# Transposes of normalised tiles and attention shares by DMA, eight rotating PSUM banks, and recurrence buffers laid out anew

### What is the reference?

```python
def layer_norm(x, g, b):
    mu = jnp.mean(x, axis=-1, keepdims=True)
    var = jnp.mean(jnp.square(x - mu), axis=-1, keepdims=True)
    return (x - mu) * lax.rsqrt(var + 1e-5) * g + b

def hybrid_mixer(x, ...):
    proj = x @ w_in                                  # 2048 -> pool 1024 | lru 1024 | gate 1024
    y_pool = multiscale_pool(u_pool, w_pool, b_pool, pool_scale)
    h = rg_lru(causal_depthwise_conv(u_lru, conv_w, conv_b), w_a, b_a, w_x, b_x, lam)
    return jnp.concatenate([y_pool, h * jax.nn.gelu(u_gate)], axis=-1) @ w_out

def memory_cross_attention(x, mem, w_q, w_k, w_v, w_o):   # 4 heads of 512, 256 memory tokens
    p = jax.nn.softmax(q @ k.T * 512 ** -0.5, axis=-1)
    return (p @ v) @ w_o

def reference(x, mem, ...):                          # DEPTH = 1, ALPHA = 2 ** 0.25
    x = layer_norm(ALPHA * x + hybrid_mixer(x, ...), ln1_g, ln1_b)
    x = layer_norm(ALPHA * x + memory_cross_attention(x, mem, ...), ln2_g, ln2_b)
    return layer_norm(ALPHA * x + jnp.square(jax.nn.relu(x @ w_ff1)) @ w_ff2, ln3_g, ln3_b)
```

### What was edited?

The transposes of TensorE, their PSUM copies on ScalarE and the identity are gone. SyncE instead issues one transposing DMA for each half of a norm tile and one for each tile of shares, bf16 from SBUF to SBUF, 80 in all. The next cast into B0 or B1 waits for the transfer that read it. The column groups rotate over all eight banks. The recurrence buffers are placed anew in A, and the eight x tiles are mapped to other parts of A, so that the first ones fall on buffers that come free early; their loads start after the last convolution, and the load of tile t waits until tile t - 2 has landed. Parts of the diff that only declare semaphores or stubs are left out.

```diff
         def xft(t):
-            return A[:, 2048 * t:2048 * (t + 1)]
+
+            r = (4, 5, 6, 7, 2, 0, 1, 3)[t]
+            return A[:, 2048 * r:2048 * (r + 1)]
 
 
...
-        OU, OXC, OTA, OTI, OA, OUP, OQ, OR = 0, 2080, 4128, 6176, 8224, 10272, 12352, 13392
+        OXC, OTA, OTI, OA, OU, OUP, OQ, OR = 0, 2048, 4096, 6144, 8192, 10272, 12352, 13392
...
             def next_bank():
-                b = turn[0] % 6
+                b = turn[0] % 8
                 turn[0] += 1
                 return b
-
-            def turn_bank():
-                turn[1] += 1
-                return 6 + turn[1] % 2
 
...
-            def turn_norm(li, p, t):
-
-                for h in range(2):
-                    b = turn_bank()
-                    take(b)
-                    e.wait_ge(*a_cast.at(li, p, t, h))
-                    if li == 0 and p == 0 and t == 0 and h == 0:
-                        e.wait_ge(*g_id.at("id"))
-                    for c in range(8):
-                        ins = e.transpose(bank_b(b)[:, c * 128:(c + 1) * 128], Bq[h][:, c * 128:(c + 1) * 128],
-                                          ident[:, :])
-                    ins.then_inc(*m_tr.up(li, p, t, h))
-                    BANKS["tr", li, p, t, h] = b
-                    hold(b, 1, a_xT, li, p, t, h)
-
-            def turn_p(p, t):
-                b = turn_bank()
-                take(b)
-                e.wait_ge(*v_p.at(p, t))
-                for c in range(8):
-                    ins = e.transpose(bank_b(b)[:, c * 128:(c + 1) * 128], pv(t)[:, c * 128:(c + 1) * 128],
-                                      ident[:, :])
-                ins.then_inc(*m_pt.up(p, t))
-                BANKS["pt", p, t] = b
-                hold(b, 1, a_pt, p, t)
-
             def project_out(p):
 
                 order = lagged_order()
+                while turn[0] % 8:
+                    turn[0] += 1
                 e.wait_ge(*v_y.at(G0[p] + NSTEP[p] - 2))
...
-                    if cb == 3 and t in (2, 3, 4, 6, 7):
-                        turn_norm(0, p, (2, 3, 4, 6, 7).index(t))
...
             def scores(p, hp, t):
                 if t == 0:
                     ring_wait(("m", p, hp, 0))
                     ring_wait(("m", p, hp, 1))
                 if hp == 0:
-                    e.wait_ge(*a_xT.at(0, p, t, 1))
+                    e.wait_ge(*d_tr[0].at(0, p, t))
+                    e.wait_ge(*d_tr[1].at(0, p, t))
                 cols(lambda k: Xv[:, k, t * 128:(t + 1) * 128], [("m", p, hp, 0), ("m", p, hp, 1)], 8,
                      m_s1, ("s", p, hp, t), a_e, (p, t, 2 * hp + 1))
 
             def attention(p):
                 scores(p, 0, 0)
-                turn_norm(0, p, 5)
                 scores(p, 0, 1)
                 for t in range(8):
                     if t + 2 < 8:
                         scores(p, 0, t + 2)
-                    if t == 1:
-                        turn_norm(0, p, 6)
                     scores(p, 1, t)
-                    if t == 2:
-                        turn_norm(0, p, 7)
-                    if t >= 2:
-                        turn_p(p, t - 2)
-                turn_p(p, 6)
-                turn_p(p, 7)
                 for half, t in B_ORDER:
                     if half == 0:
-                        e.wait_ge(*a_pt.at(p, t))
+                        e.wait_ge(*d_pt[t % 2].at(p, t))
                     for cb in (2 * half, 2 * half + 1):
                         if t == 0:
                             ring_wait(("vo", p, cb))
                         cols(lambda k: PT[:, k, t * 128:(t + 1) * 128], [("vo", p, cb)], 8,
                              m_o, ("o", p, cb, t), v_res, (1, p, cb, t))
-                    if half == 1 and t in (2, 3, 5):
-                        turn_norm(1, p, (2, 3, 5).index(t))
...
             def mlp(p):
-                turn_norm(1, p, 3)
-                e.wait_ge(*a_xT.at(1, p, 3, 1))
+                for h in range(2):
+                    e.wait_ge(*d_tr[h].at(1, p, 3))
 
                 for half in range(2):
                     for c in range(12):
                         if half == 0 and c % 2 == 0:
                             ring_wait(("ff1", p, 0, c // 2))
                         if half == 1 and c == 0:
-                            e.wait_ge(*a_xT.at(1, p, 7, 1))
+                            e.wait_ge(*d_tr[0].at(1, p, 7))
+                            e.wait_ge(*d_tr[1].at(1, p, 7))
                         b = next_bank()
                         take(b)
                         up_group(p, 0, c, half, b)
                         BANKS["ff1", p, 0, c, half] = b
                         hold(b, 1, a_h, p, 0, c, half)
-                        if half == 0 and c in (2, 4, 7, 9):
-                            turn_norm(1, p, 4 + (2, 4, 7, 9).index(c))
...
+                if g == 24:
+                    for t in (4, 6, 7):
+                        e.wait_ge(*d_ot[t].at(0))
...
-                if g == 25:
-                    for t in range(2, 6):
-                        e.wait_ge(*d_ot[t].at(0))
...
                 e.wait_ge(*v_n.at(li, p, t))
                 for h in range(2):
                     if t > 0:
-                        e.wait_ge(*m_tr.at(li, p, t - 1, h))
-                    elif h == 0:
-                        e.wait_ge(*(m_tr.at(0, p, 7, 1) if li else m_ga.at("x", G0[p] + NSTEP[p] - 1)))
+                        e.wait_ge(*d_tr[h].at(li, p, t - 1))
+                    elif li:
+                        e.wait_ge(*d_tr[h].at(0, p, 7))
+                    else:
+                        e.wait_ge(*m_ga.at("x", G0[p] + NSTEP[p] - 1))
                     act(Bq[h][:, :], xft(t)[:, h * 1024:(h + 1) * 1024], AF.Copy).then_inc(*a_cast.up(li, p, t, h))
-
-            def xT_out(li, p, t):
-                if t == 0 and li == 0 and p == 0:
-                    for n in range(2):
-                        e.wait_ge(*d_stg[n].at(30 + n))
-                if t == 0 and li == 1:
-                    e.wait_ge(*m_s1.at(p, 1, 7))
-                for h in range(2):
-                    e.wait_ge(*m_tr.at(li, p, t, h))
-                    act(Xv[:, 8 * h:8 * h + 8, t * 128:(t + 1) * 128],
-                        bank_b(BANKS["tr", li, p, t, h]).rearrange("p (c t) -> p c t", c=8), AF.Copy).then_inc(
-                            *a_xT.up(li, p, t, h))
...
-                rstd(0, p, 0)
-                cast(0, p, 0)
-                for t in range(6):
-                    rstd(0, p, t + 1)
-                    xT_out(0, p, t)
-                    cast(0, p, t + 1)
+                for t in range(7):
+                    rstd(0, p, t)
+                    cast(0, p, t)
                 exps(p, 0)
                 rstd(0, p, 7)
-                xT_out(0, p, 6)
                 cast(0, p, 7)
-                exps(p, 1)
-                exps(p, 2)
-                xT_out(0, p, 7)
-                pt_out(p, 0)
-                for t in range(3, 8):
+                for t in range(1, 8):
                     exps(p, t)
-                    pt_out(p, t - 2)
-                pt_out(p, 6)
-                pt_out(p, 7)
-                rstd(1, p, 0)
-                cast(1, p, 0)
-                for t in range(3):
-                    rstd(1, p, t + 1)
-                    xT_out(1, p, t)
-                    cast(1, p, t + 1)
-                xT_out(1, p, 3)
...
-                    e.wait_ge(*m_pt.at(p, t - 2))
+                    e.wait_ge(*d_pt[t % 2].at(p, t - 2))
...
+            def turn_tile(li, p, t):
+
+                for h in range(2):
+                    e.wait_ge(*a_cast.at(li, p, t, h))
+                    e.dma_start_transpose(out=Xv[:, 8 * h:8 * h + 8, t * 128:(t + 1) * 128],
+                                          in_=Bq[h][:, :]).then_inc(*d_tr[h].up(li, p, t, by=16))
+
...
-                e.wait_ge(*v_y.at(G0[p] + NSTEP[p] - 1))
+
+                e.wait_ge(*v_conv.at("cast", G0[p] + NSTEP[p] - 1))
                 for t in range(8):
-                    if t == 5:
+                    if t == 1:
                         e.wait_ge(*v_mix.at(p, 7))
+                    if t == 4:
+                        e.wait_ge(*v_y.at(G0[p] + NSTEP[p] - 1))
+                    if t >= 2:
+                        e.wait_ge(*d_xt[t - 2].at(p))
                     e.dma_start(out=xft(t), in_=xtok[p * T + t * 128:p * T + (t + 1) * 128, :]).then_inc(
                         *d_xt[t].up(p, by=16))
-                    if t == 5:
+                    if t == 4:
                         e.wait_ge(*m_pu.at(p, 7))
                         e.wait_ge(*m_pool.at(p, 7))
                         load_gb(0, p)
-                e.wait_ge(*v_n.at(0, p, 7))
+
+                e.wait_ge(*m_out.at(p, *lagged_order()[0]))
+                if p == 0:
+                    for n in range(2):
+                        e.wait_ge(*d_stg[n].at(30 + n))
+                for t in range(8):
+                    turn_tile(0, p, t)
                 load_gb(1, p)
```

(70 more changed lines are left out.)

### What did one profiled run look like?

How to read it: one execution, slowest core, us unless ns; L and a number is a source line. 1 busy time by engine, 2 the same in 40 slices (tenths; PEclk the granted TensorE clock), 3 DMA queues, 4 the chain that set the end, 5 groups by cost and what they waited for, 6 DMA issues and landing times.

```text
span 3043.2 us, 35543 instructions; the slowest of 8 cores (3029.6 to 3043.2 us)
## 1 busy us (share of the span) xinstructions
PE 2892.3 (95%) x14144; PEld 1358.1 (45%) x14144; DVE 1075.4 (35%) x1335; ACT 881.6 (29%) x1106; POOL 176.5 (6%) x268
## 2 busy tenths in 40 slices
PE   5788998899899999999999999998999999999997
PEld 2454544344444444444444444444444444444443
DVE  3755367275801101001005587658301001011025
ACT  2666455043430120120120165143510210210213
POOL 1000000000000000000000000000000000000005
PEclk8999999899999999999999999999999999999998
DMA  9999887923353443443446644523444533434432
GB/s 157 160 167 153 140 140 134 240 84 84 57 114 71 83 79 70 83 76 63 90 84 143 155 82 97 155 96 72 90 84 77 91 72 68 89 70 80 82 61 111
DMA packets 49234, 311.77 MB, mean 102 GB/s; under 512 B 7088, under 2 KB 8368, under 8 KB 13488
## 3 DMA queue, kind: packets, MB, share of 16 engines
q0 software_dynamic: 38112, 254.89, 47.0%
q1 hardware_dynamic: 10960, 54.61, 5.0%
HBM read 522.40 MB, written 25.17 MB: 180 GB/s over the span
## 4 chain that ended last, share of the span: by engine, by line
PE 85%; DMA 8%; DVE 3%; issue 2%; ACT 1%; POOL 0%; POOLq 0%; DVEq 0%; ACTq 0%; SPq 0%
PE pd L607 40%; PE pd L721 29%; PE pd L454 13%; DMA RG<-wall 6%; DVE A L1013 2%; DMA A<-xtok 1%; PE pd L502 1%; DMA v_s<-X 1%; PE pd L650 1%; PE pd L521 1%; PE pd L516 1%; PE pd L622 1%; ACT H L780 0%; ACT A L780 0%; ACT X L780 0%
## 5 line engine op out<-in xcount | busy, mean ns | idle before, releaser
L607 PE MATMUL pd<-RG,H 128*128 128x512 bf16 x5440 | 1185.8, 380 | 20.2 <-DVE A L1013 20.2
L721 PE MATMUL pd<-X,RG 128*128 128x512 bf16 x4096 | 886.7, 379 | 3.9 <-ACT X L780 3.9
L607 PEld LDWEIGHTS pd<-RG,H 128*128 128x128 bf16 x5440 | 532.9, 98 | 664.9 <-issue 32.0
L721 PEld LDWEIGHTS pd<-X,RG 128*128 128x128 bf16 x4096 | 400.3, 98 | 485.1 <-issue 4.2
L1016 DVE TENSOR_TENSOR A<-A,pd 128x512 f32<-128x512 f32 x192 | 131.7, 686 | 1093.9 <-PE pd L607 1093.9
L780 ACT ACTIVATE pd<-pd 128x1024 f32<-128x1024 f32 (+1 forms) x152 | 132.7, 873 | 1239.2 <-PE pd L721 1239.2
L1013 DVE SCALAR_TENSOR_TENSOR A<-A,pd 128x512 f32<-128x512 f32 x192 | 130.7, 681 | 457.2 <-PE pd L607 377.1
L1252 POOL DMA_DIRECT2D RG<-wall x208 | 110.2, 532 | 2540.7 <-PE pd L607 1029.8
L454 PE MATMUL pd<-X,RG 128*128 128x512 bf16 x1024 | 227.5, 383 | 4.0 <-DMA RG<-wall 3.5
L780 ACT ACTIVATE H<-pd 128x1024 bf16<-128x1024 f32 (+2 forms) x184 | 167.9, 912 | 37.1 <-PE pd L454 21.0
L454 PE MATMUL pd<-RG 128*128 128x512 bf16 x768 | 170.3, 382 | 7.4 <-DMA RG<-wall 6.1
(11 more groups left out here) (88 smaller groups left out, 1348.4 us busy)
## 6 DMA issues: line engine op xcount, KB each, us to landing
RG<-wall POOLq DMA_DIRECT2D x208, 1024.0 KB, 10.5
A<-xtok SPq DMA_DIRECT2D x16, 1024.0 KB, 31.8
RG<-lnp SPq DMA_DIRECT2D x12, 1024.0 KB, 7.8
RG<-m_s POOLq DMA_DIRECT2D x8, 1024.0 KB, 6.9
RG<-v_s POOLq DMA_DIRECT2D x8, 1024.0 KB, 7.6
out_tok<-A SPq DMA_DIRECT2D x8, 1024.0 KB, 4.0
out_tok<-A SPq DMA_DIRECT2D x16, 512.0 KB, 2.6
H<-xpk POOLq DMA_DIRECT2D x4, 1024.0 KB, 25.3
```

Source lines behind the costliest of these rows:

```text
L607: ins = e.matmul(bank(b), lhsT=lhs(n), rhs=rhs, start=(n == 0), stop=(n == nk_each * len(blocks) - 1))
L721: ins = e.matmul(bank(b), lhsT=s[:, k * 256 + o:k * 256 + o + 128], rhs=Xv[:, k, half * 512:(half + 1) * 512], start=(k == 0), stop=(k == ...
```

### How fast was the old version?

| | before |
|---|---|
| time, median of 3 runs | 3044.78 us (3043.73 to 3046.4) |
| profiled execution | 3044.71 us, span 3043.2 us on core 3 |
| spans of the 8 cores | 3029.6 to 3043.2 us |
| mean granted TensorE clock, core 3 | 0.980 |
| TensorE matmul busy | 2892.3 us, 95% |
| TensorE weight load busy | 1358.1 us, 45% |
| VectorE busy | 1075.4 us, 35% |
| ScalarE busy | 881.6 us, 29% |
| chain that ended last | TensorE 85%, DMA 8%, VectorE 3%, issue 2%, ScalarE 1% |

### Faster or slower?

The kernel now needs 0.75% less time.

The changed kernel takes 0.9925 of the time of the kernel before (95% interval 0.9905 to 0.9945), which is 22.8 us off 3045 us. The forecast was 52 us, so the direction was right and the size was off by more than half. Times and ratios leave out executions in which the cores of a die ran at a clearly lower granted clock; on the chip of the first four experiments six of the 13 that are counted for the kernel before still had a core at 0.970 to 0.973, so the ratios there come out some 0.002 too low, and its time there is given as 3045.7 us, the median of the other seven.

What follows compares the result with a forecast made beforehand. TensorE, busy for 95% of the span, was taken to set the end almost everywhere. Transposes 45, their waits 11 and bank waits 8, less 12 for new waits, gave 52 us off 3044.8, or 2993 us, range 2965 to 3050.

Steps and rivals of the forecast that it cites:

- The gain on TensorE: In TensorE's queue: the 640 transposes, 45.1 us busy, and the waits directly ahead of them, 11.1 us, all leave.
- The x tiles and eight banks: TensorE's 20.2 us wait for VectorE to free a bank: earlier first x tile and eight banks save 8 us.
- A normal transposing transfer: Norm tiles: a 256 KB half takes 5 us, from 2.6 us of a 512 KB store, doubled for small pieces and contention.
- The new waits: Norm stages, the second being tight: casts and transfers before the MLP starts cost 6 us in each pass, 12 in the sum.
- The strongest way to a slower kernel: Second norm: 10 us a half, 20 us a tile, costs 74 us more each pass, giving 3129 us; slower overall 0.21.

Runs made afterwards that it cites:

- the first four experiments: Changed kernel with light weight loads, 2994.68 us; kernel before with them, 3045.36; changed kernel with plain copies, 2994.1 and 2994.22; kernel before with new x loads and layout, 3051.14.

### Why was the prediction right in direction and wrong in size?

- **The gain on TensorE: right.** The prediction took 45.1 us for the transposes that leave TensorE's queue and 11.1 us for the waits ahead of them, 56 us. With the weight loads beside the transfers cut to a sixteenth, the changed kernel took 2994.7 us against 3045.7 us for the kernel before on the same chip, 51 us less; the same cut in the old kernel changed nothing (3045.4 us). TensorE was busy for 41 us less there (2851.1 against 2892.3 us, slowest cores), and its waits in the two stretches of norms and attention fell by 18 us, from 30.6 to 12.2 us. With plain copies instead of transposes the kernel took 2994.2 us.
- **The x tiles and eight banks: a gain of 8 us was forecast, and a loss came.** The prediction took 8 of the 20.2 us in which TensorE waited for VectorE to free a bank, because the x tiles would come earlier. Only 7.3 of the 20.2 us stood where the x tiles land. There the average wait over the eight cores rose from 7.4 to 15.7 us. With the new layout and the paced x loads alone it was 10.7 us, and that kernel took 3051.1 us, some 5 us more than the kernel before. The loads wait for one another, so the chain that ended last held three of them in a row (31.8, 7.1 and 13.5 us) in place of one of 33.1 us. With six banks instead of eight the changed kernel was no slower (3010.1 and 3013.6 us) and its wait there was 11.0 us.
- **A normal transposing transfer: overestimated.** The prediction put a 256 KB half at 5 us, by twice the 2.6 us of a plain 512 KB store. The median half of a norm tile landed in 3.3 us. The Trainium skill (Advanced Engine Details and Errata, section X-Bar Transpose (TRN2)) says that transposing transfers are as fast as regular ones; here 256 KB took 3.3 us transposed into SBUF and 2.1 us as a plain copy to DRAM, so this case's traces don't bear it out, though the two destinations differ.
- **The new waits: the step that failed.** The prediction charged 6 us a pass, 12 us in all, and treated a transfer's time as one number. Where the transfers ran beside light weight loads even that was too much: TensorE waited 1.9 us for them on the slowest core. Beside the full weight loads of the attention a half took up to 25.9 us. On the slowest core of the longest execution TensorE waited 22.3 us for transfers outright. More came by way of the cast that must wait, the reciprocal deviation that ScalarE works out behind it and VectorE's normalisation behind that: all its waits in the stretches of norms and attention were 50.4 us, against 12.2 us with light weight loads. The granted clock in these stretches was 0.96 there and 0.99 with light loads. In the usual execution the charge that fits is the distance from 2994.7 to 3022.3 us, 28 us.
- **The metric is the slowest of eight cores: not thought of.** The prediction argued from one core. In the profiled execution five of the eight cores took 2986.3 to 2995.6 us, close to the 2993 us forecast. But the loss falls at changing places: cores 3, 5 and 6 took 3005.8, 3040.4 and 3005.7 us. Before, the cores lay 14 us apart, now 54 us, and the kernel takes the worst.

That the kernel without the stalls comes so near to the forecast (51 against 52 us) is partly luck: the 8 us for x tiles and banks were a loss, and the 12 us charged for waits were hardly needed there, two errors that cancel.

**The main cause** of the small gain: moving the 640 transposes off TensorE is worth about 51 us together with the rest of the change, and transposing transfers of the norm tiles that overlap bulk weight loads into SBUF gave most of 28 us of it back on the slowest core. With lighter weight loads alone the time fell from 3022.3 to 2994.7 us, and with plain copies for the norm tiles alone to 2998.9 us, and the cores came together from 54 to 12 and 18 us; so it takes both, the transposing transfers and the full weight loads. That single stalled packets are the link is argued from the traces: every core over 3000 us has packets of more than 5 us in these stretches, and no other core has. The strongest way to a slower kernel that the prediction named, 10 us for every half, was the right kind of danger with the wrong shape: only a few halves were slow.

What stays open is why packets stall. The plain copy that cured it had larger packets, didn't transpose and wrote to DRAM, all at once; copies into SBUF in packets of the same size weren't tried. Nor was it tried to keep full weight loads out of the norm stages by a wait, which would turn the diagnosis into a remedy, or to transpose by DMA with the old x loads, which would show what these cost in the changed kernel. The Trainium skill (DMA: Bandwidth & Descriptors, section Rules for kernel authors) says that a transpose next to ordinary DMAs needs nothing, in a rule on corrupted results. No run here shows otherwise as to results. As to time there was something to heed: packets of up to 8.2 us stood beside such a pair, against 2.5 us at most in the same stretches before.

### What carries over to other kernels?

Work that leaves the bottleneck engine for DMA should be costed by its slowest landing beside the heaviest other traffic, not by its median, and on several cores by the worst core; look at the spread of the spans as soon as the result is there. Before a transfer takes over a step, look at who must wait for it in program order: one reused buffer and one in-order engine passed a 21.6 us transfer on to ScalarE and VectorE, and in the end to TensorE. Loads that are started later don't land earlier, and loads that wait for one another add up on the path (31.8, 7.1 and 13.5 us here): pace them only if what they compete with is on the path. Look in which stretch a wait grew before you give it a cause: 10 of the 16 us by which TensorE's wait for VectorE grew stood where no transfer was transposed.

### What did the runs show of the hardware?

- A transposing transfer of 128 x 1024 bf16 from SBUF to SBUF landed in 3.1 us at the least and 3.3 us in the median, also in a stretch with no weight load beside it. Its issue took SyncE 1.25 us in the median and up to 7.9 us, where the issue of a plain copy of the same 256 KB took 0.32 us. As a plain copy to DRAM it landed in 2.1 us in the median.
- The 80 transposing transfers brought 133708 - 49234 = 84474 packets more; 80 x 1024 = 81920 of the queue's packets are of 256 bytes, that is 1024 for each transfer.
- The same overlap comes out very differently on two cores of one execution: the second half of tile 4 was issued 3.8 us after the first of the two pairs of weight loads on both core 0 and core 5, and took 9.2 us on one and 21.6 us on the other. In the slow case the weight loads beside it suffered as well: the next pair took 15.2 and 17.8 us instead of 6.1 and 9.3 us.
